# Six up-projections of the MLP placed between the last turns of mixer A's eighth head

## What was changed

From the fourth normalised tile of the MLP's first token group on (2,400 ns later in the list's own clock), each turn of mixer A in which no projection is left may put one "up" item between its other work and its product with V; items over tokens 512 to 1,023 follow once tile 7 is normalised. The stage of the MLP skips what was done. Such items take their PSUM bank from the two that the output sums use, the relu's result goes to two staging places of the attention, and the activations of the first token group of even layers lie in the first head unit. The normalised tiles before their transpose move from the first head unit to the third slot of the heads' outputs and places behind it, with waits on ScalarE for what was there.

```diff
+UP_AFTER = 2400
...
+        self.ups, self.up_from = [[("up", li, 0, 0, fcc, m) for fcc in range(8)] for m in range(2)], [None, None]
...
+    def early_up(self):
+        order = self.order
+        for m in (0, 1):
+            if self.up_from[m] is None and ("NT", ("M", self.li, 0), 4 * m + 3) in order.done:
+                self.up_from[m] = order.clk + UP_AFTER
+        for m in (1, 0):
+            if self.up_from[m] is not None and self.up_from[m] <= order.clk and len(self.ups[m]) > (len(self.ups[0]) if m else 0):
+                order.put(self.ups[m].pop(0), 8 * mm_ns(512))
+                return
...
         st.slot()
+        if k < K and not st.big:
+            st.early_up()
         for i, n in enumerate(prev):
             order.need_if(("near", li, n))
             order.put(("pv", li, n), 2 * 57 * step_ns(n))
...
                 for m, (m0, m1) in enumerate(MOV[tg]):
+                    if ("up", li, tg, fq, fcc, m) in order.done:
+                        continue
...
-        elif kind in ("O", "bKV", "bKT", "bKC", "bQ") or kind in ("KC", "KT") and it[2] == 0 or kind == "NT" and it[1] == ("N", 0):
+        elif kind in ("O", "bKV", "bKT", "bKC", "bQ") or kind in ("KC", "KT") and it[2] == 0 or kind == "NT" and it[1] == ("N", 0) or it in EARLY_UPS:
             keys = [it]
...
+    HN_EARLY = (A_OT + 4 * NTOK, A_OT + 4 * NTOK + 2048, A_OT + 4 * NTOK + 4096, A_STG + 4096)
...
-    def AT_ap(fcc, c0, c1):
+    def AT_ap(li, tg, fcc, c0, c1):
+        if li % 2 == 0 and tg == 0:
+            return bf(2 * (fcc * 1024 + c0), c1 - c0)
         return bf(M_AT + 2 * (fcc * 1088 + c0), c1 - c0)
 
     def rel_ap(i, w):
-        return f32(M_REL + i * 2048, w)
+        return f32(M_REL + i * 2048 if i < 3 else A_STG + (i - 3) * 2048, w)
...
+                if ph[0] == "M" and ph[1] % 2 == 0 and ph[1:] not in begun:
+                    begun.add(ph[1:])
+                    act.wait_ge(t_fill.sem, t_fill[(ph[1], "O", 2, OT_ORDER[-1], 1)])
+                    act.wait_ge(p_cast.sem, p_cast[(ph[1], "V", 7, 8)])
+                    act.wait_ge(d_kc.sem, d_kc[(ph[1], 7)])
+                    act.wait_ge(d_kv[2].sem, d_kv[2][(ph[1], "last")])
...
-                if relus >= 3:
-                    act.wait_ge(v_act.sem, v_act[("n", relus - 3)])
-                act.activation(out=rel_ap(relus % 3, m1 - m0), in_=PS[BANK[it]][:, 0:m1 - m0], func=AF.Relu).then_inc(
+                if REL_BEFORE[relus] is not None:
+                    act.wait_ge(v_act.sem, v_act[("n", REL_BEFORE[relus])])
+                if it in EARLY_UPS and (fcc, m_i) == (0, 0):
+                    for sg in range(2):
+                        act.wait_ge(d_kv[sg].sem, d_kv[sg][(li, "last")])
+                act.activation(out=rel_ap(REL_SLOT[relus], m1 - m0), in_=PS[BANK[it]][:, 0:m1 - m0], func=AF.Relu).then_inc(
```

More of the change, by code:

```diff
@@ L668 @@
 ORDER, SLOT, BEFORE, LAST_USE = place_weights(build_order())
+ATTENTION_ENDS = {li: max(i for i, it in enumerate(ORDER) if it[0] == "pv" and it[1] == li) for li in (0, 2)}
+EARLY_UPS = [it for i, it in enumerate(ORDER) if it[0] == "up" and it[1] in ATTENTION_ENDS and i < ATTENTION_ENDS[it[1]]]
 def banks_of(items):
@@ L827, in hn_ap @@
     def hn_ap(ph, i, t):
-        base = {("N", 0): A_OT + 4 * NTOK, ("N", 2): A_OT + 2 * NTOK, ("M", 0, 0): 0, ("M", 0, 1): 0, ("M", 2, 0): 0, ("M", 2, 1): 0}.get(ph, N_HN)
+        if ph[0] == "M" and ph[1] % 2 == 0:
+            return bf(HN_EARLY[i], 1024 if t < 16 else 512)
+        base = {("N", 0): A_OT + 4 * NTOK, ("N", 2): A_OT + 2 * NTOK}.get(ph, N_HN)
         return bf(base + i * 2048, 1024 if t < 16 else 512)
@@ L978, in _build @@
     d_y = [signal(f"d_y{i}") for i in range(3)]
+    UPS = [it for it in ORDER if it[0] == "up"]
+    REL_SLOT = [3 + EARLY_UPS.index(it) % 2 if it in EARLY_UPS else n % 3 for n, it in enumerate(UPS)]
+    REL_BEFORE = [max((m for m in range(n) if REL_SLOT[m] == s), default=None) for n, s in enumerate(REL_SLOT)]
     def norm_gain(ph):
@@ L1340, in mlp_tile @@
                         for half in range(2):
-                            m = pe.matmul(PS[bank][64 * half:64 * half + 64, :], AT_ap(fcc, lc, lc + 64), ring_o(w, fcc % 2, half),
+                            m = pe.matmul(PS[bank][64 * half:64 * half + 64, :], AT_ap(li, tg, fcc, lc, lc + 64), ring_o(w, fcc % 2, half),
                                           start=(fcc == 0), stop=(fcc == 7), skip_group_check=True)
@@ L1357, in mlp_tile @@
                             pe.wait_ge(v_act.sem, v_act[(li, tg, fq, 7, lastm)])
-                        m = pe.matmul(PS[bank][0:R, :], AT_ap(fcc, lc, lc + R), ring_o(w, fcc % 2, dh),
+                        m = pe.matmul(PS[bank][0:R, :], AT_ap(li, tg, fcc, lc, lc + R), ring_o(w, fcc % 2, dh),
                                       start=(fcc == 0), stop=(fcc == 7))
@@ L1403, in scalar_program @@
         squares = relus = 0
+        begun = set()
         for it in ORDER:
@@ L1418, in scalar_program @@
                     act.wait_ge(d_hn[0].sem, d_hn[0][key])
+                if ph[0] == "M" and ph[1] % 2 == 0 and ph[1:] not in begun:
[4 more added lines that the diff above has]
+                    act.wait_ge(d_kv[2].sem, d_kv[2][(ph[1], "last")])
+                    for sg in range(3):
+                        act.wait_ge(d_kt[sg].sem, d_kt[sg][(ph[1], "last")])
+                if ph[0] == "N" and ph[1] % 2 == 1 and ph not in begun:
+                    begun.add(ph)
+                    for s in range(NHN):
+                        key = [key for key in NT_SEQ[NT:HN_AT[(ph, t)]] if HN_SLOT[key] == s][-1]
+                        act.wait_ge(d_hn[s].sem, d_hn[s][key])
                 if squares:
@@ L1799, in vector_program @@
                 dve.wait_ge(a_relu.sem, a_relu[it[1:]])
-                rel = rel_ap(relus % 3, m1 - m0)
-                dve.tensor_tensor(AT_ap(fcc, m0 - c0, m1 - c0), rel, rel, ALU.mult).then_inc(v_act.sem, v_act.up(it[1:]))
+                rel = rel_ap(REL_SLOT[relus], m1 - m0)
+                dve.tensor_tensor(AT_ap(li, tg, fcc, m0 - c0, m1 - c0), rel, rel, ALU.mult).then_inc(v_act.sem, v_act.up(it[1:]))
                 v_act.now[("n", relus)] = v_act.n
@@ L1999, in sync_program @@
                                        in_=ktok_ap(s, R, n2 * 128)).then_inc(d_kt[s].sem, d_kt[s].up((li, h, pr), 16))
+                d_kt[s].now[(li, "last")] = d_kt[s].n
             elif kind == "KC" and it[2] > 0:
```

## What the kernel has to compute

```python
for i in range(DEPTH):                              # 4
    h = rms_norm(x, norm_mix_g[i])
    # even i: mixer A; per head a = softmax(q0 k0 + bias) - lam * softmax(q1 k1 + bias)
    #         o = rms_norm(a @ v) * (1 - lam_init);  o = concat(heads) @ a_w_o
    # odd i:  mixer B
    x = x + o
    h = rms_norm(x, norm_mlp_g[i])
    x = x + jnp.square(jax.nn.relu(h @ w_up[i])) @ w_down[i]    # 1024 -> 4096 -> 1024
return rms_norm(x, final_norm_g)
```

## Baseline

| | us |
|---|---|
| median of 3 runs | 3418.78 |
| lowest, highest | 3409.96, 3491.98 |
| the profiled execution: its time | 3412.62 |
| its span on the slowest core (core 4; the cores span 3398.6 to 3411.6) | 3411.6 |
| TensorE busy | 3242.5 (95%) |
| VectorE busy | 1771.2 (52%) |
| ScalarE busy | 1460.8 (43%) |
| TensorE's share of the chain that ended last | 82% |

### Its profile

How to read it: one execution, slowest core, us unless ns; L and a number is a source line. 1 busy time by engine, 2 the same in 40 slices (tenths; PEclk the granted TensorE clock), 3 DMA queues, 4 the chain that set the end, 5 groups by cost and what they waited for, 6 DMA issues and landing times.

```text
span 3411.6 us, 73847 instructions; the slowest of 8 cores (3398.6 to 3411.6 us)
## 1 busy us (share of the span) xinstructions
PE 3242.5 (95%) x24434; PEld 1764.5 (52%) x24434; DVE 1771.2 (52%) x3415; ACT 1460.8 (43%) x2787; POOL 787.0 (23%) x1392
## 2 busy tenths in 40 slices
PE   5999997999998999999999999989999989999999
PEld 3666664444444544444457666644444455444444
DVE  5455656545446664353454655664444556534444
ACT  4566667313125762131247666652221267412212
POOL 2555544111110001111135555521011100011110
PEclk8999999999999999999999999999999999999999
DMA  7757454868465338494676566547675542645653
GB/s 163 95 83 90 78 83 64 94 77 115 55 91 76 44 48 113 57 116 54 87 109 93 83 85 91 74 71 81 93 91 81 75 62 39 98 67 94 107 80 90
DMA packets 565388, 285.53 MB, mean 84 GB/s; under 512 B 304378, under 2 KB 522468, under 8 KB 565028
## 3 DMA queue, kind: packets, MB, share of 16 engines
q0 software_dynamic: 275648, 173.24, 41.8%
q1 hardware_dynamic: 289380, 107.57, 16.5%
HBM read 360.10 MB, written 43.78 MB: 118 GB/s over the span
## 4 chain that ended last, share of the span: by engine, by line
PE 82%; DMA 5%; issue 4%; ACT 4%; DVE 4%; SPq 1%; POOL 0%; DVEq 0%; ACTq 0%; POOLq 0%
PE ps L1358 26%; PE ps L1325 25%; PE ps L1113 6%; PE ps L1158 6%; PE ps L1083 4%; PE ps L1308 3%; PE ps L1193 3%; PE ps L1130 3%; DMA RING<-mlp_w_down 2%; PE ps L1288 2%; PE ps L1239 1%; ACT ARENA L1464 1%; DVE ARENA L1661 1%; ACT ARENA L1421 1%; PE ps L1341 1%
## 5 line engine op out<-in xcount | busy, mean ns | idle before, releaser
L1325 PE MATMUL ps<-HT,RING 128*128 128x512 bf16 (+1 forms) x5120 | 921.9, 342 | 0.4 <-issue 0.4
L1532 DVE TENSOR_TENSOR X<-ps,X 128x512 f32<-128x512 f32 x832 | 569.0, 689 | 652.3 <-PE ps L1358 465.6
L1358 PE MATMUL ps<-RING,ARENA 128*128 128x512 bf16 x4096 | 890.6, 379 | 5.7 <-DMA RING<-mlp_w_down 5.7
L1521 ACT ACTIVATE ARENA<-ps 128x512 f32<-128x512 f32 (+1 forms) x640 | 320.5, 522 | 1254.4 <-PE ps L1325 1242.5
L1325 PEld LDWEIGHTS ps<-HT,RING 128*128 128x128 bf16 x5120 | 431.4, 98 | 490.0 <-issue 6.5
L1358 PEld LDWEIGHTS ps<-RING,ARENA 128*128 128x128 bf16 x4096 | 399.1, 98 | 487.0 <-issue 9.8
L1801 DVE TENSOR_TENSOR ARENA<-ARENA 128x512 bf16<-128x512 f32 (+1 forms) x640 | 371.8, 598 | 526.7 <-ACT ARENA L1521 526.4
L1464 ACT ACTIVATE ARENA<-ps 128x1024 bf16<-128x1024 f32 (+2 forms) x608 | 554.4, 961 | 148.2 <-PE ps L1083 146.5
L1821 POOL DMA_DIRECT2D RING<-mlp_w_up x128 | 112.7, 883 | 1290.0 <-PE ps L1358 435.3
L1113 PE MATMUL ps<-ARENA 128*128 128x129 bf16 x4640 | 330.8, 221 | 18.8 <-DVE ARENA L1661 13.5
L1113 PEld LDWEIGHTS ps<-ARENA 128*128 128x128 bf16 x4640 | 289.8, 98 | 72.9 <-issue 40.3
(11 more groups left out here) (119 smaller groups left out, 2569.9 us busy)
## 6 DMA issues: line engine op xcount, KB each, us to landing
RING<-mlp_w_up POOLq DMA_DIRECT2D x128, 512.0 KB, 10.0
RING<-mlp_w_down POOLq DMA_DIRECT2D x128, 512.0 KB, 16.3
a_k_prompt<-ARENA SPq DMA_DIRECT2D x128, 128.0 KB, 2.0
a_v_prompt<-ARENA SPq DMA_DIRECT2D x128, 128.0 KB, 2.6
RING<-a_w_qkv POOLq DMA_DIRECT2D x48, 256.0 KB, 9.1
RING<-b_w_qkv POOLq DMA_DIRECT2D x18, 512.0 KB, 8.3
X<-x_prompt SPq DMA_DIRECT2D x16, 512.0 KB, 9.8
y_prompt<-ARENA SPq DMA_DIRECT2D x16, 512.0 KB, 2.7
```

Of the source, the lines that this page charges most:

```text
L1325: m = pe.matmul(PS[bank][:, 0:m1 - m0], ring_w(w, 256)[:, c, (fcc % 2) * 128:(fcc % 2) * 128 + 128], hT_ap(c, m0, m1), start=(c == 0), sto ...
L1358: m = pe.matmul(PS[bank][0:R, :], AT_ap(fcc, lc, lc + R), ring_o(w, fcc % 2, dh), start=(fcc == 0), stop=(fcc == 7))
L1521: act.activation(out=rel_ap(relus % 3, m1 - m0), in_=PS[BANK[it]][:, 0:m1 - m0], func=AF.Relu).then_inc(a_relu.sem, a_relu.up(it[1:]))
L1532: return dve.tensor_tensor(X[0:R, t, dh * 512:dh * 512 + 512], PS[bank][0:R, :], X[0:R, t, dh * 512:dh * 512 + 512], ALU.add)
```

## Measured

Change in run time: +0.44%.

| | before | with the change |
|---|---|---|
| median of 8 runs, us | 3415.74 | 3426.57 |
| lowest, us | 3408.16 | 3421.88 |
| ratio | | 1.0044, 95% interval 1.0033 to 1.0055 |
| the profiled execution: span of the slowest core | 3411.6 | 3422.6 |
| mean span of its 8 cores | 3405.2 | 3414.3 |

The kernel became slower by 0.44%, about 15 us.

The account below looks back on a forecast made before the run. No engine was taken to bound the end of mixer A's eighth head; each turn is a chain across engines, so only TensorE's idle time can be won. 4.5 us in each of two layers, 9 off 3414, gave 3405 us, range 3393 to 3421.

Parts of the forecast that it names:

- TensorE is idle about 7 us where the ups stand, and that idle time can be won.: Some 20 us before mixer A's eighth head ends, TensorE gaps sum to about 7 us in the first layer, 6 in the third.
- An up is longer than any gap, so it closes the gap of its turn; 4.5 us are won per layer.: At the head's end, a 1.77 us up closes its turn's gap; two thirds won, 4.5 us per layer, 9 us in all.
- Six relus are 3.1 us on ScalarE and just fit.: At the head's end, ScalarE, already 17.6 of 20 us busy, has just enough room for six relus of 0.52 us.
- The losing side: Relus and squares delay next turns in full while ups take the sums' banks: 13 us lost, 3428 us; 0.01 over 2% slower.
- The base: Starting time of the whole kernel before the change: 3414 us, the middle of runs at 3410 and 3419.

## Review

### Why the prediction was wrong

The forecast was 3405 us, 9 us less than the 3414 it took for before, with 3393 to 3421 as the range and a difference under 2%. Measured: 3426.6 us, ratio 1.0044 (1.0033 to 1.0055), some 15 us more. The difference is under 2%, but the direction and the range missed.

The main cause of the outcome is the place of the early ups' squares in VectorE's list, and most of all in the first two of the six early ups of each mixer A layer. These two stand in the turns in which VectorE still writes the last normalised tiles. Each engine works in list order, so VectorE idles 2.31 us for the first up's relu, then writes two normalised tiles (2.48 us), and only then adds the output sum that frees a PSUM bank; TensorE stands still 3.00 us and once more 1.20 us, and its clock falls to half, so that the second up takes 3.36 us instead of 1.89. With all six ups in place and only their squares moved behind VectorE's other work of the turn, the stretches up to the first down-projections of layers 0 and 2 were 1.8 us shorter than before each (1.0 and 1.2 us against a kernel with no early up), where the change made them 2.2 and 3.4 us longer, and the ratio was 1.0013. With those two ups alone the kernel took 1.0026 times its time before; with four ups, started after the last normalised tile, 0.9991 times. The traces show in the other 0.0018 the MLPs' share below and a second gap, 1.98 us in front of the head's last product with V, where the bias products stand behind the last early square (1.15 us before, 0.24 us with the squares moved).

Step by step:

- "TensorE is idle about 7 us where the ups stand, and that idle time can be won." The idle time was there, and waits for exponentials did shrink, from 1.9 to 0.4 us in layer 0. But idle time as a whole grew from 11.4 to 12.8 us.
- "An up is longer than any gap, so it closes the gap of its turn; 4.5 us are won per layer." This is the step that failed. It counted the gap as free room for TensorE. The sum gave no price to what the up needs in order to start (one of the two banks that VectorE empties) or to what its square does to the items behind it on VectorE; both stood only in the sentence on how it could end slower. With the squares alone moved, the add came 3.00 us earlier (568.37 instead of 571.37), and the stretch up to layer 0's first down-projection took 73.3 us, where before took 75.1 and the change 77.3. So the place of the square was the term left out: it turned a gain of 1.8 us, 0.4 of it for a half sum that moved out, into a loss of 2.2. A wait of 2.52 us of the next up for a bank stayed. What the shared bank costs by itself no run shows.
- "Six relus are 3.1 us on ScalarE and just fit." Put into the one window of 20 us they would not fit, as 17.6 and 3.1 are 20.7; but the ups spread over more than that window, and ScalarE had room: its busy time in 560 to 580 us fell from 17.59 to 11.75 us because the stretch waited. The tight resource was the order on VectorE, not ScalarE's busy share.
- The clock was not in the sum. Before, the half clock held 0.9 and 2.1 us per core at the two heads' ends; with the change 7.7 and 7.7 us (the list of before, run with the moved buffers, had 2.6 and 2.1). In layer 0 TensorE's busy time there rose by 0.8 us (63.7 to 64.5) though 0.4 us of work had left the stretch, so about 1.2 us of 2.6 were the slower clock and 1.4 idle time.
- The forecast said nothing of the MLP behind the head. Two MLPs took 2.8 us more, 0.9 of it for two half sums that moved into them. Ten ups instead of sixteen behind the head leave no place for the last output sum, which holds a ring slot through 27.8 us of down-projections. With that sum put ahead of them the wait for up-weights went to zero and one MLP became 1.8 us shorter, 0.4 of it for the half sum that left it; in the other a wait for down-weights took its place, and the gain there is not settled. With the squares moved the MLPs took 5.0 us more than before, so what that kernel still lost lay there and not at the heads' ends.
- The losing side was put at 3428 us, by twelve squares and relus that each delay the next turn. That the measured time is near it is luck, as the sum behind it is not what happened: the first two ups of each layer alone cost 0.0026 of the 0.0044, and four that start later cost nothing.
- The slowest core counts. The mean span of the 8 cores is 11 us longer over the executions that the ratio uses (3403.3 to 3414.4), and the distance from it to the slowest grew from 5.8 to 8.9 us. It does not follow the half clock at the heads' ends: with the squares moved (3.4 and 3.0 us of it) the distance is 9.1 us, with the first two ups alone (6.7 and 6.7 us) it is 7.4. In the three kernels in which the last output sum stands behind the down-projections it is 8.9 to 9.3, and 7.4 with the first two ups alone or with that sum put first, where it does not. The cause is open.
- The base was 3414, the middle of two times of before. Its 16 later executions average 3410.2, so the base was about 4 us high; that does not touch the direction.

The moved buffers and their new waits cost nothing that was seen: with no up early and all else kept, one execution took 3409.8 us beside 3410.2 us of before.

### What to carry to other kernels

Before work is put into a gap of TensorE, list what it takes from the other engines in order, not only how busy they are: which bank it needs, who empties that bank, and what stands behind its follow-up work in that engine's queue. Start fillers only when the engine that frees their banks has no burst of other work left, and place the follow-up behind that engine's urgent items. When items leave a stretch, look for small items that lived between them: here one output sum lost its place and kept a weight slot for 27.8 us.

### What was not expected of the hardware

The half clock came with short gaps, and the longest gap alone does not tell when. Each count is over 16 cases, 8 cores at two heads' ends. The list of before, run in two kernels, met it in 7 cases with no gap over 1.28 us, and in 11 with none over 1.46 us. With four ups started later and gaps of 1.44 to 1.53 us it came in 6. With the six ups put between the other items in their old order, where the longest gap was 1.84 us, it came in 15, and TensorE ran at half clock for 5.1 and 3.4 us. With the squares moved and gaps of 2.44 to 2.70 us it was 14, and 3.4 and 3.0 us. With the change and gaps of 3.00 to 3.55 us it was 16, and 7.7 us. A stall of about 4 us in total is therefore dearer than its own length: the up behind it ran at 3.36 us instead of 1.89.
